# Rewriting the recurrent mixer of a two-layer streaming encoder: float32 gates, four-tile rings, other load places

**Profile.** One profiled execution on the slowest core, in us unless ns is written; L12 is line 12 of the kernel. 1 busy time (PEld: TensorE's weight loads), 2 busy tenths in 40 slices (PEclk: granted clock), 3 DMA queues, 4 the chain that ended last, 5 costly groups with the idle time before them and its releaser, 6 DMA issues.

```text
span 807.4 us, 7871 instructions; the slowest of 8 cores (802.2 to 807.4 us)
## 1 busy us (share of the span) xinstructions
PE 758.7 (94%) x3138; PEld 505.0 (63%) x3138; DVE 302.0 (37%) x390; ACT 218.2 (27%) x306; POOL 216.3 (27%) x100
## 2 busy tenths in 40 slices
PE   3999999999999999999798979999999999999975
PEld 2778788888888888888577754444644343553411
DVE  4773212443211444467778887100002211421102
ACT  4633222323221342344346462100100001320001
POOL 0164354445443765544652201000000000000000
PEclk9999999999999999999799999999999999999998
DMA  8922333332332224230770289999988999999995
GB/s 245 310 97 95 115 118 105 105 103 81 103 105 78 72 86 155 82 103 27 251 269 26 79 288 340 326 339 331 345 303 291 333 335 327 344 319 345 320 340 175
DMA packets 47603, 165.74 MB, mean 205 GB/s; under 512 B 6224, under 2 KB 6352, under 8 KB 47568
## 3 DMA queue, kind: packets, MB, share of 16 engines
q1 hardware_dynamic: 46320, 163.99, 61.1%
q10 hardware_dynamic: 1248, 1.25, 0.6%
HBM read 164.96 MB, written 0.26 MB: 205 GB/s over the span
## 4 chain that ended last, share of the span: by engine, by line
PE 80%; DVE 8%; DMA 6%; issue 3%; ACT 2%; SPq 1%; DVEq 0%; ACTq 0%
PE bank L1275 15%; PE bank L1276 15%; PE bank L1277 15%; PE bank L1390 15%; PE bank L1365 9%; PE bank L1377 5%; DMA raw_early<-weights_dram 4%; DMA raw_hg<-weights_dram 2%; DVE lru_x L963 2%; PE bank L1451 1%; DVE sqsum L837 1%; PE bank L1452 1%; PE bank L1420 1%; DVE act_lo L969 1%; DVE lru_i L1000 1%
## 5 line engine op out<-in xcount | busy, mean ns | idle before, releaser
L427 POOL TENSOR_TENSOR w_lo<-raw_early,w_hi 128x1024 fp32r<-128x1024 f32 (+1 forms) x75 | 186.4, 2492 | 212.2 <-ACT w_hi L535 212.2
L1275 PE MATMUL bank<-hg_hi,w_hi 128*128 128x512 f32 x384 | 151.7, 395 | 16.6 <-DVE w_lo L427 13.4
L1276 PE MATMUL bank<-hg_lo,w_hi 128*128 128x512 f32 x384 | 150.7, 392 | 0.0
L1277 PE MATMUL bank<-hg_hi,w_lo 128*128 128x512 f32 x384 | 150.5, 392 | 0.0
L535 ACT ACTIVATE w_hi<-raw_early 128x1024 fp32r<-128x1024 f32 (+1 forms) x79 | 81.1, 1032 | 159.2 <-PE bank L1277 144.6
L1275 PEld LDWEIGHTS bank<-hg_hi,w_hi 128*128 128x128 f32 x384 | 72.8, 189 | 33.2 <-issue 14.9
L1277 PEld LDWEIGHTS bank<-hg_hi,w_lo 128*128 128x128 f32 x384 | 72.9, 190 | 15.5
L1276 PEld LDWEIGHTS bank<-hg_lo,w_hi 128*128 128x128 f32 x384 | 72.9, 190 | 15.2 <-issue 0.2
L853 DVE TENSOR_TENSOR tmp<-bank,rstd 128x512 f32<-128x512 f32 x44 | 30.1, 691 | 116.4 <-PE bank L1277 116.4
L1275 PE MATMUL bank<-act_hi,w_hi 128*128 128x512 f32 x176 | 68.6, 390 | 0.5 <-DVE act_lo L913 0.5
L1276 PE MATMUL bank<-act_lo,w_hi 128*128 128x512 f32 x176 | 68.5, 389 | 0.0
(11 more groups left out here) (231 smaller groups left out, 955.7 us busy)
## 6 DMA issues: line engine op xcount, KB each, us to landing
raw_early<-weights_dram SPq DMA_DIRECT2D x124, 512.0 KB, 6.5
raw_act<-weights_dram SPq DMA_DIRECT2D x48, 512.0 KB, 13.7
raw_ring<-weights_dram SPq DMA_DIRECT2D x42, 512.0 KB, 15.0
raw_hg<-weights_dram SPq DMA_DIRECT2D x41, 512.0 KB, 13.0
h<-weights_dram SPq DMA_DIRECT2D x24, 512.0 KB, 11.3
raw_scanned<-weights_dram SPq DMA_DIRECT2D x20, 512.0 KB, 14.5
raw_early<-weights_dram SPq DMA_DIRECT2D x8, 384.0 KB, 3.1
early_raw<-weights_dram SPq DMA_DIRECT2D x4, 512.0 KB, 18.8
```

Of the source, the lines that this page charges most:

```text
L427: unit.tensor_tensor(lo[:, cols], raw(b)[:, cols], hi[:, cols].bitcast(F32), ALU.subtract).then_inc(done, 1)
L1275: nc.tensor.matmul(dst, hi, x_hi[:, k, :], start=(k == 0), stop=False)
L1276: nc.tensor.matmul(dst, hi, x_lo[:, k, :], start=False, stop=False)
L1277: mm = nc.tensor.matmul(dst, lo, x_hi[:, k, :], start=False, stop=(k == k_tiles - 1))
```

**Starting point.**

| | before |
|---|---|
| time, median of 3 runs | 810.83 us (810.38 to 810.84) |
| the profiled execution: its time, its span | 809.48 us, 807.4 us |
| TensorE busy in the span | 758.7 us (94%) |
| VectorE, ScalarE, GpSimd busy | 302.0, 218.2, 216.3 us |
| read from HBM | 164.96 MB |
| chain that ended last | TensorE 80%, VectorE 8%, DMA 6% |

**Reference program.**

```python
def swiglu(x, w_gu, w_down):
    g, u = jnp.split(x @ w_gu, 2, axis=-1)
    return (jax.nn.silu(g) * u) @ w_down

def rg_lru_block(h, w_in, conv_w, conv_b, gate_w, gate_b, a_param, w_out):
    xb, yb = jnp.split(h @ w_in, 2, axis=-1)
    gate = jax.nn.gelu(yb)                               # the gate branch
    xc = conv_b                                          # causal conv of 4 taps
    for k in range(CONV_WIDTH):
        xc = xc + xpad[:, k:k + S] * conv_w[k]
    xblk = xc.reshape(B, S, LRU_BLOCKS, LRU_BLOCK_W)     # 4 blocks of 256 channels
    gates = jnp.einsum('bshi,ghij->gbshj', xblk, gate_w).reshape(2, B, S, D_RNN) + gate_b[:, None, None, :]
    r, i = jax.nn.sigmoid(gates[0]), jax.nn.sigmoid(gates[1])
    log_a = -LRU_C * r * jax.nn.softplus(-a_param)
    a = jnp.exp(log_a)
    u = jnp.sqrt(-jnp.expm1(2.0 * log_a)) * (i * xc)
    _, hseq = lax.associative_scan(combine, (a, u), axis=1)   # h = a * h_before + u
    return (hseq * gate) @ w_out

# layer 0: h += 0.5 swiglu(norm h); h += rg_lru_block(norm h); h += 0.5 swiglu(norm h); keys and values
# layer 1: h += 0.5 swiglu(norm h); h += attention(norm h);    h += 0.5 swiglu(norm h); final norm
```

**Change tried.** The gate branch and the gates become plain float32 products (`whole_block` and `gates`), straight from the loaded weights and from the conv output, without heads and rests; only the eight conv projections keep the three passes. The first tap of the conv and the square of the decay go from VectorE to ScalarE (as `Identity` with scale and bias, and as a second exponential). GpSimd makes no rests from the third conv projection on and no product of the recurrence; VectorE makes those rests. The per-tile buffers `lru_r` and `lru_i` shrink from eight tiles to four, and rounds wait for them. On TensorE the first conv tile comes before the sum of squares. The four projections whose weights were loaded and split long ahead are now in the ordinary stream. Load places change: the memory that is used to the end holds 12 instead of 9 from the start, all 8 places of `act` come free at the mixer's start, and 9 passing places are used before the mixer's buffers need the memory. The eight dummy products (`keep_clock(8)`) before the output projection are gone.

```diff
-RAW_PLACES = {"early": (RAW_EARLY, -1, N_BLOCKS), "act_upper": (4, LRU0 - 1, N_BLOCKS), "prefix": (4, LRU0 + 1, N_BLOCKS),
-              "hg": (8, XB[DT - 1], N_BLOCKS), "slot0": (2, LAST_IN_SLOT[0], N_BLOCKS),
...
-              "slot3": (2, LAST_IN_SLOT[3], N_BLOCKS), "act_lower": (4, GATE[-1], N_BLOCKS),
-              "scanned": (RAW_LRU, OUT + 2, N_BLOCKS)}
+RAW_PLACES = {"early": [(-1, N_BLOCKS)] * RAW_EARLY, "more": [(-1, N_BLOCKS)] * 3,
+              "first": [(-1, until) for until in (LRU0 + 2, XB[3] + 1, LRU0 + 2, XB[3] + 1, XB[3] + 1, XB[5] + 1,
+                                                  XB[3] + 1, XB[5] + 1, LRU0 + 2)],
+              "act": [(LRU0 - 1, N_BLOCKS)] * 8, "prefix": [(LRU0, N_BLOCKS)] * 4, "hg": [(XB[DT - 1], N_BLOCKS)] * 8,
+              "last": [(OUT + 4, N_BLOCKS)]} | {"slot" + str(n): [(LAST_IN_SLOT[n], N_BLOCKS)] * 2 for n in range(RING)}
...
 def rest_on_pool(b):
-    return b >= RING
+    return RING <= b < XB[2]
...
+            def first_tap(t):
+                if t in (0, 2):
+                    wait_left(act, t // 2)
+                if t >= 4:
+                    act.wait_ge(w_used, GATE[(t - 4) // 2] + 1)
+                    act.wait_ge(lru_gated, t - 3)
+                act.wait_ge(drained, LRU0 + t + 1)
+                nc.scalar.activation(lru_x[:, t % 4, :], xpad[:, t % 2, 0:S], ACT.Identity,
+                                     bias=vec[:, V_CONVB + t:V_CONVB + t + 1],
+                                     scale=vec[:, V_CONVW + t:V_CONVW + t + 1]).then_inc(conv_first, 1)
...
-                nc.scalar.activation(th[:, t % 2, :], lru_r[:, t, :], ACT.Tanh, bias=lc[:, 10, t:t + 1],
-                                     scale=lc[:, 10, t:t + 1]).then_inc(lru_decay, 1)
-                nc.scalar.activation(lru_r[:, t, :], lru_r[:, t, :], ACT.Exp, bias=lc[:, 11, t:t + 1],
-                                     scale=lc[:, 11, t:t + 1]).then_inc(lru_decay, 1)
+                r = lru_r[:, t % 4, :]
+                for dst, fn, row in ((th[:, t % 2, :], ACT.Tanh, 10), (asq[t], ACT.Exp, 3), (r, ACT.Exp, 11)):
+                    nc.scalar.activation(dst, r, fn, bias=lc[:, row, t:t + 1],
+                                         scale=lc[:, row, t:t + 1]).then_inc(lru_decay, 1)
...
-            def rest_of_conv(t):
-                dve.wait_ge(xc_rounded, t + 1)
-                nc.vector.tensor_tensor(actv_lo[:, t % 4, :], lru_x[:, t % 4, :], actv_hi[:, t % 4, :].bitcast(F32),
-                                        ALU.subtract).then_inc(xc_split, 1)
...
+            drain_conv_input(0)
+            split_weights(XB[0])
+            conv(0)
+            drain_conv_input(1)
+            split_weights(XB[1])
+            conv(1)
+            drain_conv_input(2)
+            conv(2)
             drain_conv_input(3)
             conv(3)
-            rest_of_conv(3)
...
+            recurrence_inputs(0)
+            gated_inputs(0)
+            scans(0)
+            product(0)
             drain_conv_input(4)
+            split_weights(XB[4])
             conv(4)
+            drain_conv_input(5)
+            split_weights(XB[5])
+            conv(5)
+            recurrence_inputs(1)
             gated_inputs(1)
...
+            scans(1)
+            product(1)
             drain_conv_input(6)
             conv(6)
...
             drain_conv_input(7)
             conv(7)
...
+            recurrence_inputs(2)
             gated_inputs(2)
...
+            scans(2)
+            product(2)
             recurrence_inputs(3)
             gated_inputs(3)
...
+            scans(3)
+            product(3)
...
+            def gates(hb):
+                wait_loaded(GATE[hb])
+                pe.wait_ge(conv_done, 2 * hb + 2)
+                for n in range(4):
...
+                    for k in range(2):
+                        at = g * 512 + k * 256 + ot * P
+                        mm = nc.tensor.matmul(gate_bank(hb, n)[:, :], raw(GATE[hb])[:, at:at + P],
+                                              lru_x[:, (2 * hb + k) % 4, :], start=(k == 0), stop=(k == 1))
+                    mm.then_inc(gate_done if n < 3 else w_used, 1)
...
-            for k in range(3):
-                gate_block(k)
+            conv_inputs(0)
             sum_prefix_squares(1)
...
-            gate_block(3)
-            conv_inputs(0)
-            for k in range(4, DT):
-                gate_block(k)
             conv_inputs(1)
+            pe.wait_ge(band_gained, 1)
+            for k in range(DT):
+                whole_block(YB[k], 1, k, DT, band_g, bank[0:2], HALF, None)
             conv_inputs(2)
+            turn_gate(0)
+            turn_gate(1)
+            conv_inputs(3)
...
             gates(0)
-            conv_inputs(3)
             conv_inputs(4)
+            conv_inputs(5)
             gates(1)
-            for t in range(5, DT):
-                conv_inputs(t)
-            turn_gate(0)
-            turn_gate(1)
+            conv_inputs(6)
+            conv_inputs(7)
             gates(2)
             gates(3)
...
-            pe.wait_ge(gate_drained, 4 * 2 + 2)
-            keep_clock(8)
-            project(0, y_f32, lambda k: pe.wait_ge(y_product, (0, 0, 0, 0, 1, 1, 2, 2)[k] + 1))
+            project(0, y_f32, lambda k: pe.wait_ge(y_product, k // 2 + 1))
```

More of the change, by code:

```diff
@@ L56 @@
 LRU0 = DOWN1[-1] + DT
[L57 to L61, removed]
+XB = [LRU0 + n for n in (0, 1, 10, 11, 13, 14, 16, 17)]
+YB = [LRU0 + 2 + n for n in range(DT)]
+GATE = [LRU0 + n for n in (12, 15, 18, 19)]
 OUT = GATE[-1] + 1
@@ L96 @@
 HALF_B_BEHIND = (0, 1, 0)
[L98 to L123, removed]
@@ new lines @@
+W_SLOT = {b: n % RING for n, b in enumerate(SPLITS)}
+for late, same in ((6, 4), (7, 5)):
+    W_SLOT[XB[late]] = W_SLOT[XB[same]]
+SPLIT_BEHIND = {b: max((n for n in SPLITS if n < b and W_SLOT[n] == W_SLOT[b]), default=b - RING) for b in SPLITS}
+LAST_IN_SLOT = [max(b for b in SPLITS if W_SLOT[b] == n) for n in range(RING)]
+LEAD = 9
+RAW_PLACES = {"early": [(-1, N_BLOCKS)] * RAW_EARLY, "more": [(-1, N_BLOCKS)] * 3,
[3 more added lines that the diff above has]
+              "last": [(OUT + 4, N_BLOCKS)]} | {"slot" + str(n): [(LAST_IN_SLOT[n], N_BLOCKS)] * 2 for n in range(RING)}
@@ L131, in raw_places @@
 def raw_places():
-    freed = {(name, n): before for name, (count, before, _) in RAW_PLACES.items() for n in range(count)}
+    windows = {(name, n): window for name, list_of in RAW_PLACES.items() for n, window in enumerate(list_of)}
+    freed = {place: before for place, (before, _) in windows.items()}
     places = []
     for b in range(N_BLOCKS):
-        free = [place for place in freed if (place[0] == "early" or RAW_PLACES[place[0]][1] < b - RAW_EARLY)
-                and b < RAW_PLACES[place[0]][2]]
+        free = [place for place, (before, until) in windows.items() if (before < 0 or before < b - LEAD) and b < until]
@@ L163, in pieces @@
     return [slice(0, HALF), slice(HALF, BLK)] if b == N_BLOCKS - 1 else [slice(0, block_columns(b))]
-def place_in_stage(b):
-    return b - max(start for start in (OUT, *FFN, Q, O) if start <= b)
 def rest_on_pool(b):
-    return b >= RING
-EARLY_AT = {GU1[-1] + 2 * t + RING: t for t in range(EARLY)}
-POOL_RESTS = [sum(rest_on_pool(n) for n in range(b)) for b in range(N_SPLIT + 1)]
+    return RING <= b < XB[2]
+POOL_RESTS = {b: sum(rest_on_pool(n) for n in SPLITS if n < b) for b in SPLITS}
+DVE_RESTS = {b: sum(not rest_on_pool(n) for n in SPLITS if n < b) for b in SPLITS}
 def shape_tables(chunk):
@@ L238, in trunk_program @@
             act_lo = sb("act_lo", [P, DT * S], F32R, where=part)
-            lru_r = sb("lru_r", [P, DT, S], where=part)
-            lru_i = sb("lru_i", [P, DT, S], where=part)
             lru_x = sb("lru_x", [P, 4, S], where=part)
+            band_g = sb("band_g", [P, DT, BAND], where=part)
+            th = sb("th", [P, 2, S], where=part)
+            lru_r = sb("lru_r", [P, 4, S], where=part)
+            lru_i = sb("lru_i", [P, 4, S], where=part)
             xpad = sb("xpad", [P, 2, CONV - 1 + S + 1], where=part)
[L243 to L251, removed]
+            sb("after_xpad", [P, 184], where=part)
+            raw_more = sb("raw_more", [P, 3, BLK], where=part)
         with ExitStack() as part:
@@ L256, in trunk_program @@
             raw_act = sb("raw_act", [P, 8, BLK], where=part)
-            raw_scanned = sb("raw_scanned", [P, RAW_LRU, BLK], where=part)
+            raw_first = sb("raw_first", [P, 9, BLK], where=part)
+        with ExitStack() as part:
+            sb("before_products", [P, 24 * BLK], where=part)
             products = sb("products", [P, FT * BAND], where=part)
@@ L269, in trunk_program @@
             score_scale = sb("score_scale", [P, 2], where=part)
+            raw_last = sb("raw_last", [P, BLK], where=part)
         rope_a, rope_b = (rstd[:, n * HEADS * ROPE:(n + 1) * HEADS * ROPE].rearrange("p (n r) -> p n r", r=ROPE)
@@ L285, in raw @@
```

(178 more changed lines are left out.)

135 lines of the change are left out of this document (49 added, 86 removed).

**Estimate beforehand.** TensorE's work was to bound the mixer, and a DMA weight stream of unchanged length the end. Despite some 11 us of extra products, the projection would end near 491 us instead of about 502, 11 us earlier: 800 us, range 793 to 807.

**Effect.** The edit hardly moved the run time (-0.2%).

The changed kernel takes 809.40 us (median) against 810.79 us of the kernel before, a ratio of 0.998 (95% interval 0.9971 to 0.9989): faster by some 1.5 us, a seventh of the 11 us that were forecast. Executions in which cores of a die ran at a lower clock are left out of all comparisons here; where that leaves four cores of a profile, it is said.

What follows compares the result with a forecast made beforehand.

Steps and rivals of the forecast that it cites:

- the 11 us that were forecast: Mixer's output projection: ends near 491 us instead of about 502, 11 us earlier, all kept to the end.
- some 11 us more: Mixer, TensorE: 16 gate-branch and 32 gate products in plain float32 cost some 11 us more than three passes.
- the forecast's 87 us of products and some sums: Mixer, TensorE by order of work: about 87 us of products, a few of sums and turns, until its gates end.
- its gates end near 473 us; the last recurrence needs some 12 us more, of which the first projection blocks hide most: Mixer's end: TensorE's gates finish near 473 us, recurrence adds some 12 us, mostly hidden; projection ends near 491 us.
- All of it reaches the end: Behind the mixer: the weight stream keeps its length, so the mixer's 11 us earlier handover gives 800 us.
- The rival named in the forecast: Mixer's four rounds: program order ties ScalarE to VectorE's scans, each waits 4 us more, 815 us; slower given 0.10.

**Why the prediction was wrong.**

The forecast was faster, 800 us; it became faster, by 1.5 us instead of 11. The main cause is that the mixer's second half is a chain of ScalarE and VectorE in program order, not of TensorE's products: with the order of these two engines' instructions alone changed, the kernel took 804.28 us, 4.9 us less, while 14.4 us less of TensorE's gate products were worth 2.1 us. By the mean of the cores the mixer became 4.5 us shorter, where 11 were forecast, and the first network, not in the forecast, 2.2 us longer.

**The extra float32 passes cost no more than was counted, where TensorE bounds.** The step "some 11 us more" was a little high: the gate branch took 13.7 us for 16 products, 0.86 each, against 0.68 for three passes at 0.23, so the 48 products of branch and gates cost some 8.6 us more at the full clock. Leaving out half of the branch's products shortened the mixer by some 7 us, all that was taken out. Behind the first gates the extra passes are mostly hidden.

**The start of the mixer came out as forecast, even better.** With the conv tile ahead of the sum of squares TensorE ran from the network's end at 384.1 us to 464.1 us without a gap, to the end of the third gates: 80.0 us, where the forecast's 87 us of products and some sums left 84.5.

**The step that failed was "its gates end near 473 us; the last recurrence needs some 12 us more, of which the first projection blocks hide most".** It put the chain on TensorE to the last gates. Counted from the network's end, the gates ended after 94.7 us instead of 91.4 and the projection after 116.6 instead of 109.4, on the profiled core. The last recurrence itself, 12.4 us from the last gates to its product, was as forecast. Two terms were missing, 10.9 us together, against 4.5 us of the better start. TensorE waited 5.4 us for the conv of tiles 6 and 7: their projections were finished at 457.2 us, but VectorE drained them only behind the scans of the pair before. VectorE in the order of time, changed kernel:

```profile
461.23 0.42 DVE L961 TENSOR_TENSOR sq<-lru_r,bank 128x256 f32<-128x256 f32 x1
461.57 0.68 DVE L912 TENSOR_TENSOR xpad<-bank,rstd 128x512 f32<-128x512 f32 x1
463.21 2.33 DVE L921 SCALAR_TENSOR_TENSOR lru_x<-xpad,vec,lru_x 128x512 f32<-128x512 f32 x3 [0.96 <-ACT lru_x L560]
465.45 0.68 DVE L912 TENSOR_TENSOR xpad<-bank,rstd 128x512 f32<-128x512 f32 x1
467.10 2.33 DVE L921 SCALAR_TENSOR_TENSOR lru_x<-xpad,vec,lru_x 128x512 f32<-128x512 f32 x3 [0.96 <-ACT lru_x L560]
```

The drain (L912) stands right behind the product of the pair before (L961); each conv (L921) waits for ScalarE's first tap. The products of the four pairs came at 438.5, 461.2, 480.9 and 491.3 us, so the pairs with convs take 22.7 and 19.7 us; TensorE's work for one is 17.8 us (gates to gates, 421.7 to 439.5). ScalarE closes the loop:

```profile
466.26 0.81 ACT L560 ACTIVATE lru_x<-xpad,vec 128x512 f32<-128x512 f32 x1 [3.08 <-DVE xpad L912]
467.09 1.28 ACT L578 ACT_TABLE_LOAD   x1
468.38 1.26 ACT L578 ACTIVATE lru_r<-bank,half_gate_b 128x512 f32<-128x512 f32 x2
...
475.03 1.28 ACT L602 ACT_TABLE_LOAD   x1
```

ScalarE idles 3.08 us for the drain, takes the tap, and only then loads a table and reads gates that TensorE had in part finished at 459 us. The Trainium skill, page "ScalarE: Activation LUTs", section "What ACT_TABLE_LOAD costs", gives 1283 ns for a load; this trace agrees with 1.28 us, twice for each pair, on the chain. The drain of some 1380 ns that the same section adds to a switch does not show here: the next instruction starts 0.01 to 0.02 us behind the load.

The second missing term is the clock: behind the 5.4 us of waiting the last gates took 9.34 us for 6.87, and behind the wait for the last product the next eight rows of the projection took 6.69 us (granted clock 0.54 from 491.8 to 498.5 us), where eight cost 3.67 in the kernel before. Together that is 5.5 us. With the order changed the last gates took 3.67 and 3.70 us in two halves.

Some 3 us of this term go with a part of the change for which the forecast had no term: the eight dummy products that were taken out. They had filled most of the wait for the last product. TensorE in the kernel before, and then in the changed kernel:

```profile
483.18 3.61 PE L1420 MATMUL bank<-tab 128*128 128x256 f32 x16
...
496.52 3.67 PE L1390 MATMUL bank<-raw_early,sq 128*128 128x512 f32 x8 [0.82 <-DVE sq L1012]
```

```profile
491.86 3.75 PE L1296 MATMUL bank<-raw_act,sq 128*128 128x512 f32 x4 [4.41 <-DVE sq L961]
```

L1420 is the dummies, 3.6 us; without them TensorE idles 4.41 us there instead of 0.82, and the clock is low behind it. No run puts them back, so what they would save is not shown.

**"All of it reaches the end" held among the variants of the changed kernel; for the change itself it is open.** From the first gate-up product of the second streamed network to the end of the span, by the mean of the cores, it takes 189.4 us in the changed kernel, 189.2 with the order changed, 188.8 with half of the gates' products left out and 188.3 with an added constant of VectorE computed later, for starts at 615.1, 611.2, 613.9 and 612.9 us: what is handed over earlier is kept. In the kernel before it takes 187.8 us from 617.3, so that of the 2.2 us by which the change comes earlier there, 1.6 are gone at the end of the two profiles. The profiled execution of the kernel before was a short one (mean of the cores 805.1 us, against 805.9 and 806.4 over two sets of eight others), so whether the change costs time there is not shown.

**Not forecast at all: the first network became 2.2 us longer.** The forecast took all up to the mixer as unchanged. One added VectorE operation of 0.2 us, a constant for the square of the decay, is the reason that was shown: with it computed two tiles later the network took 367.4 us, with the order changed as well 367.3 us, against 369.4. It has two parts. TensorE's pause near 50 us grew by 0.2 us, and four of eight cores then ran some three products at half the clock, which cost them some 1.6 us (one of eight before). And a VectorE product near 340 us, 2.95 us for 0.69, stops TensorE for 1.1 us on every core. By the mean of the cores these are 0.2, 0.6 and 1.1 us. That the 2 us reach the end is not shown: with the order changed, the constant's place made no difference to the time (a ratio to the kernel before of 0.9921 against 0.9919).

**The rival named in the forecast** (ScalarE's taps and gates tied to VectorE's scans in program order, 4 us more in each round, 815 us) was the right mechanism at a smaller size: TensorE's waits, 5.4 us and 4.4 us, sat in the last rounds alone, and the better start paid for part of them.

**What to carry to other kernels.**

A packed TensorE up to some point says nothing about what follows: for a recurrence in rounds, add up one round over all engines in program order, with the table loads, and compare it with TensorE's round; the longer one sets the period. Before taking work off VectorE and ScalarE at the price of more products, try the order of their instructions, which here was worth three times what the rewrite was worth alone. Dummy products that fill a wait should be priced before they are taken out, by the clock behind that wait; what these eight were worth was not tested. And an instruction put in the middle of a tuned pipeline, even one of 0.2 us, has to be looked for in stretches that the change does not touch.

**What the runs showed of the hardware that had not been expected.**

- A pause of TensorE that was 0.2 us longer was followed by a granted clock of half on more cores. Near 50 us it idled 1.97 to 2.03 us in the changed kernel and its three variants that kept the added constant in its place, and 16 of their 32 cores ran at half the clock behind it (four of eight in the changed kernel); it idled 1.76 to 1.83 us in the kernel before and the two with the constant moved, and 3 of their 24 cores did. Busy time by stretch of one core of the changed kernel (length, busy us of TensorE, its weight loads, VectorE, ScalarE and GpSimd, granted clock, DMA share, GB/s):

```profile
48.00:52.00 4.00, 2.03 (x10) 1.38 (x9) 2.28 (x4) 1.84 (x4) 3.57 (x2) 1.00 0.81 267
52.00:56.00 4.00, 4.00 (x12) 3.11 (x11) 3.01 (x3) 3.03 (x4) 3.99 (x2) 0.57 0.73 230
```

  TensorE was busy 2.03 of 4 us, and in the next 4 us, fully busy, was granted 0.57 of the clock.
- VectorE's product of 0.69 us took 2.95 us when a GpSimd rest had begun 0.03 us earlier: it ended 0.56 us behind that rest, which looks like waiting for it and then running. The two on one core of the changed kernel:

```profile
341.14 2.42 POOL L400 TENSOR_TENSOR w_lo<-raw_early,w_hi 128x1024 fp32r<-128x1024 f32 x1 [1.79 <-ACT w_hi L490]
```

```profile
341.17 2.95 DVE L868 TENSOR_TENSOR tmp<-tmp 128x512 f32<-128x512 f32 x1 [0.47 <-DVE tmp L810]
```

  The Trainium skill, page "SBUF — State Buffer", section "Who interferes with whom", says that a VectorE instruction with two inputs in this memory contends with a GpSimd instruction that reads it, and that whichever issues second is blocked until the first has finished; the trace agrees, with 2.95 for 0.69 us. Why the product issues 0.47 us behind its input there, on all eight cores, and at once when a constant 300 us earlier has been moved, no run here shows; it stays open.
